# A hybrid decoder layer on 8 cores: the keys' projection with tokens as rows, 320 columns wide, their norm by rows and a turn, and four rotations at later places

## The chip, the cores and the metric

The kernel runs on the 8 cores of one Trainium2 chip as one program. The cores exchange nothing: each computes one block of 128 of the 512 tokens (core pair 0/1, 2/3, ...) and one half of the output's 2048 columns, so the weights' stream differs between the two cores of a pair in the order of columns alone. The metric is the device time in microseconds of the slowest core. Each core has TensorE (PE, matmuls, and PEld, its weight loads), VectorE (DVE), ScalarE (ACT), GpSimd (POOL) and SyncE (SP), which issues every DMA here.

## The reference, cut to what matters

```python
h = _modulate(_rms_norm(x, norm1_g), shift1, scale1)         # (512, 2048)
rq, rk, rv, rg, dq, dk, dv, iq, ik, iw = jnp.split(h @ w_in, offs, axis=-1)
rk = _xpos_rotate(rk.reshape(B, L, 8, 128), pos) * (HEAD_DIM ** -0.5)
...                                                           # retention on rq, rk, rv; gate rg
dk = _rms_norm(dk.reshape(B, L, 2, 128), k_norm_g)            # keys: 2 heads of 128
ik = _rms_norm(ik, idx_k_norm_g)                              # indexer's key: one of 64
...                                                           # top-128 by iq.ik, attention on dq, dk, dv
x = x + gate1 * (jnp.concatenate([y_ret, y_dsa], -1) @ w_out)
y = jnp.square(jax.nn.relu(h2 @ w_mlp1)) @ w_mlp2             # h2: norm and modulation of x
return x + gate2 * y
# _rms_norm(x, g): x * rsqrt(mean(x*x over the last axis) + 1e-6) * g
# _xpos_rotate: x1*cos - x2*sin, x1*sin + x2*cos on even and odd features
```

## The kernel before, in words

The work is a list of units, two of which share one transfer of weights. The phases are A (the retention's keys `rk`, 16 units), B1 (keys of attention and indexer), B2 and B3 (the two halves of the retention's values `rv`), B4 (the attention's values), C1 to C4 (indexer's queries, the retention's queries, the gate, the attention's queries), WO (output projection), M1 and M2 (the MLP). B1 to B4 have 8 units each, and a unit covers two of the 16 slices of 128 input features. Unit numbers run on: B1 is 16 to 23, B2 is 24 to 31, B3 is 32 to 39.

In A to C1 and in M1 and M2 a product of f32 precision is made of three fp32r products. ACT copies the raw weights of a unit into `w_hi` (four buffers), DVE subtracts that from the raw weights of a pair of units and leaves the rest as `w_lo` in place of the raw weights, and PE multiplies `w_hi` by both parts of `h` (line 928) and `w_lo` by the high part (line 931). PE's order for a pair of units u and u+1 is: the `w_hi` products of u, the extra work `slot(u)`, the `w_hi` products of u+1, the `w_lo` products of u and of u+1, then `slot(u+1)`. In A and B1 a slice of weights is the stationary operand and 512 tokens stream past it (`features`); from B2 on a block of 128 tokens of `h` is stationary and the weights stream (`tokens`).

The extra work hangs on unit numbers. PE does `slot(u)` in its place above. ACT and DVE run behind: ACT does the slots up to u-4 ahead of copying unit u, and DVE does those up to u-3 ahead of its subtraction for the pair u, u+1.

The weights come through a ring of eight buffers of 1 MB (`raw`, two more later on). SP issues the transfers in one fixed order and, ahead of each, waits until the buffer's last owner is done with: for weights until PE has used both units, for an "ada" piece until DVE has read it. These 88 ada pieces (1 MB each) are rows of the conditioning projection; DVE multiplies each by `c_rows` and sums it (line 672). Between the subtractions of two pairs DVE reads two or three ada pieces in B1 to B3, one in B4, and it takes all of this in one fixed order.

Ten ada pieces belong to each of B1, B2 and B3. The part around the change is this. After A, ACT copies eight banks of `rk` to `rkT`; DVE rotates them two at a time at the four places `ROTATE_AT` (six instructions, lines 719 to 724), and ACT sets the results into place at `PLACE_AT` (line 456). After B1, ACT copies three banks to `dkT` and squares them (line 468), PE sums the squares over features with a column of ones (line 1086, at `K_NORM_AT`), DVE adds eps (line 730), POOL takes the power -0.5 (line 637), PE spreads the 12 results over all partitions (line 1095, at `K_SPREAD_AT`), and DVE multiplies (line 735, `k_ready`). B3's first matmul waits for `k_ready`, since it reuses those banks.

Of the kernel before, what the change touches and what calls it, by code (L numbers as in the profile page):

```python
# [20 lines left out]
ALU = mybir.AluOpType  # L21
# [27 lines left out]
A_W, B1_W, B4_W = 1024, 384, 272  # L49
# [131 lines left out]
K_NORM_AT, K_SPREAD_AT = U_B2 + 1, U_B2 + 4  # L181
# [9 lines left out]
ROTATE_AT = [U_B1 + 1 + 2 * j_ for j_ in range(4)]  # L191
# [37 lines left out]
def build(nc, x_all, x_own, vecs, tables, rot_own, masks_in, stream, out):  # L229
# [34 lines left out]
    rot_all = at("rot_all", KR + 16 * KB, [P, 2, L])  # L264
    rstd1 = at("rstd1", KR + 20 * KB, [P, L])
    t1 = at("t1", KR + 22 * KB, [P, 2, L])
    scr = at("scr", KR + 28 * KB, [P, 2, L])
    scr_b, scr_c = at("scr_b", KR + 20 * KB, [P, L]), at("scr_c", KR + 26 * KB, [P, L])
    rotated = ((scr[:, 0, :], scr[:, 1, :]), (scr_b[:], scr_c[:]))
# [15 lines left out]
    def small(name, *shape):  # L285
# [53 lines left out]
    rk_taken, b1_taken, k_squared, k_summed, kms_ready, krstd_ready, krstd_spread, k_ready = (  # L339
        sem("rk_taken"), sem("b1_taken"), sem("k_squared"), sem("k_summed"), sem("kms_ready"), sem("krstd_ready"),  # L340
        sem("krstd_spread"), sem("k_ready"))
# [45 lines left out]
    with nc.Block() as block:  # L387

        @block.sync
        def _(sp):  # L390
# [5 lines left out]
            for n, item in enumerate(ISSUE):  # L396
# [13 lines left out]
                if n == 12:  # L410
                    sp.dma_start(rot_all[:], tables[:, P:P + 2 * L].rearrange("p (a n) -> p a n", a=2)).then_inc(const_landed, 16)
                    sp.dma_start(rotq[:], rot_own).then_inc(const_landed, 16)
# [12 lines left out]
        def _(act):  # L425
# [20 lines left out]
            def slot(u):  # L446
# [11 lines left out]
                if u == U_B2 - 1:  # L458
                    act.wait_ge(used, U_B2)
                    for f in range(3):  # L460
                        copy(dkT[:, f, :], bank[:, f, :], b1_taken)
                if u == U_B2:
                    for f in range(3):
                        need(act, k_summed, f - 1)
                        if f == 0:
                            act.wait_ge(b1_taken, 3)
                            act.wait_ge(h_ready, KT)
                        act.activation(t1[:, f % 2, :], dkT[:, f, :], ACT.Square).then_inc(k_squared, 1)
                if u == U_B3 - 1:
                    act.wait_ge(used, U_B3)  # L470
                    act.wait_ge(k_ready, 3)
                    act.wait_ge(rk_placed, 16)
                    for b, at_ in enumerate((4, 5, 6, 7)):
                        copy(rv[:, b, 0:512], bank[:, at_, :], rv_taken)
                if u == U_B4 - 1:
                    act.wait_ge(used, U_B4)
                    for b, at_ in enumerate((0, 1, 2, 3)):
                        copy(rv[:, b, 512:1024], bank[:, at_, :], rv_taken)
# [172 lines left out]
        def _(dve):  # L651
# [58 lines left out]
            def slot(u):  # L710
                if u in ROTATE_AT:
                    j = ROTATE_AT.index(u)
                    x1, x2_ = rkT[:, 2 * j, :], rkT[:, 2 * j + 1, :]
                    cos, sin = rot_all[:, 0, :], rot_all[:, 1, :]
                    ta, tb = rotated[j % 2]
                    dve.wait_ge(rk_taken, 2 * j + 2)
                    dve.wait_ge(const_landed, 64)
# [10 lines left out]
                if u == K_NORM_AT:  # L728
                    dve.wait_ge(k_summed, 3)
                    dve.tensor_scalar(ms_k[:], bank[:, 3, 0:3 * NB], 1.0 / P, EPS, ALU.mult, ALU.add).then_inc(kms_ready, 1)  # L730
# [149 lines left out]
            def add_x(kt):  # L880
                dve.wait_ge(x_squared, kt + 1)
                if kt == 0:
                    dve.tensor_copy(blocks(t1[:, 0, :]), x_in[:, :, HI, 0, :]).then_inc(x_added, 1)
                else:
                    dve.wait_ge(x_added, kt)
                    dve.tensor_tensor(blocks(t1[:, 0, :]), blocks(t1[:, 0, :]), x_in[:, :, HI, kt, :], ALU.add).then_inc(x_added, 1)
# [35 lines left out]
        def _(pe):  # L922
# [104 lines left out]
            def main(u, half_):  # L1027
# [9 lines left out]
                elif name == "B1":  # L1037
                    def free(f):
                        pe.wait_ge(rk_taken, f + 1)
# [305 lines left out]
```

## Time and profile before

| what | value |
|---|---|
| median of 3 runs | 870.99 us (864.22, 870.99, 872.37) |
| profiled execution, its own time | 863.81 us |
| span of the slowest core (core 4) in it | 862.0 us |
| span of the fastest core (core 1) | 852.9 us |
| PE, DVE, ACT, POOL busy on core 4 | 790.8, 636.7, 379.9, 14.1 us |
| bytes moved by DMA on core 4 | 273.06 MB, 317 GB/s on the mean |

The metric is some 1.8 us more than the slowest core's span, which is what lies around it. Busy shares are means over phases with different limits. The page's chain of what ended last reaches back only to 769 us, in M2, so the phases in question have to be read from the time lines of their engines. The granted clock of PE differs by core and by stretch, and so do the times at which the cores reach a phase.

### The profile page before, as it was taken

The numbers are of one execution on the slowest core, as the hardware profiler recorded it, in microseconds if no ns is written. First come the engines' busy times: TensorE is split into PE (matmuls) and PEld (weight loads), VectorE is DVE, ScalarE is ACT, GpSimd is POOL, SyncE is SP. The second block draws the span as 40 slices with busy tenths as digits, with TensorE's granted clock in tenths as the row PEclk, the third lists the DMA queues.
The fourth block names the chain that finished last, engine by engine and source line by source line (L and its number), as shares of the span: only waits on it lengthen the run. The fifth ranks groups of instructions, "written<-read, shape, count | busy, mean of one in ns | idle before, by whom it ended". The sixth has DMA issues, their size and how long they took to land. (4 is left out here: it accounts for less than half of the span.)

```text
span 862.0 us, 8408 instructions; the slowest of 8 cores (852.9 to 862.0 us)
## 1 busy us (share of the span) xinstructions
PE 790.8 (92%) x3208; PEld 593.6 (69%) x3208; DVE 636.7 (74%) x634; ACT 379.9 (44%) x510; POOL 14.1 (2%) x12
## 2 busy tenths in 40 slices
PE   2478889899999999999879999799999999999997
PEld 2456677688888897434545565488888888778885
DVE  4799899599887757588796333577766877778876
ACT  5112212434313036221202432467767777777764
POOL 0100000000100000000010000000000000000000
PEclk8588778788899999999999999988888888999999
DMA  8999999989999899999999999979996999999994
GB/s 271 345 320 339 342 344 333 309 253 308 317 332 316 292 319 339 343 346 341 330 346 346 342 323 344 313 250 316 314 317 227 299 319 318 333 343 343 346 329 165
DMA packets 40168, 273.06 MB, mean 317 GB/s; under 512 B 4288, under 2 KB 4672, under 8 KB 8256
## 3 DMA queue, kind: packets, MB, share of 16 engines
q1 hardware_dynamic: 40128, 272.53, 95.0%
q8 instruction: 25, 0.41, 0.2%
q14 instruction: 15, 0.12, 0.1%
HBM read 271.99 MB, written 0.52 MB: 316 GB/s over the span
## 5 line engine op out<-in xcount | busy, mean ns | idle before, releaser
L664 DVE TENSOR_TENSOR w_lo<-raw,w_hi 128x2048 fp32r<-128x2048 f32 (+2 forms) x122 | 271.7, 2240 | 98.0 <-ACT w_hi L427 97.5
L427 ACT ACTIVATE w_hi<-raw 128x1024 fp32r<-128x1024 f32 (+2 forms) x244 | 244.6, 1037 | 153.4 <-PE bank L928 130.2
L672 DVE CUSTOM_DVE_ANT_0 raw<-raw,c_rows 128x2048 f32<-128x2048 f32 x84 | 192.1, 2296 | 30.9 <-DMA raw<-stream 30.7
L928 PE MATMUL bank<-h,w_hi 128*128 128x512 f32 x352 | 104.7, 462 | 26.7 <-DVE h L700 17.7
L928 PEld LDWEIGHTS bank<-h,w_hi 128*128 128x128 f32 x352 | 80.7, 233 | 49.3 <-DVE h L700 28.2
L928 PE MATMUL bank<-w_hi,h_hi_t 128*128 128x512 f32 x256 | 109.0, 426 | 0.7 <-issue 0.7
L928 PE MATMUL bank<-w_hi,h_lo_t 128*128 128x512 f32 x256 | 108.1, 422 | 0.0
L928 PE MATMUL bank<-w_hi,h 128*128 128x512 f32 (+1 forms) x448 | 95.2, 369 | 0.0
L928 PEld LDWEIGHTS bank<-w_hi,h 128*128 128x128 f32 x448 | 78.4, 195 | 13.2
L991 PE MATMUL bank<-raw,h 128*128 128x512 f32 x160 | 74.7, 607 | 0.0
L931 PE MATMUL bank<-w_lo,h_hi_t 128*128 128x512 f32 x232 | 69.2, 425 | 2.7 <-DVE w_lo L664 2.7
L928 PEld LDWEIGHTS bank<-w_hi,h_hi_t 128*128 128x128 f32 x256 | 54.0, 211 | 11.4 <-issue 0.9
L928 PEld LDWEIGHTS bank<-w_hi,h_lo_t 128*128 128x128 f32 x256 | 54.0, 211 | 10.6
L931 PEld LDWEIGHTS bank<-w_lo,h_hi_t 128*128 128x128 f32 x232 | 48.1, 210 | 15.3 <-DVE w_lo L664 6.0
L991 PEld LDWEIGHTS bank<-raw,h 128*128 128x128 f32 x160 | 29.2, 194 | 34.2 <-issue 34.2
L928 PE MATMUL bank<-w_hi,mid_hi_t 128*128 128x512 f32 x128 | 49.9, 390 | 0.0
L928 PE MATMUL bank<-w_hi,mid_lo_t 128*128 128x512 f32 x128 | 49.8, 389 | 0.0
L931 PE MATMUL bank<-w_lo,h 128*128 128x512 f32 (+1 forms) x224 | 48.1, 363 | 1.4 <-DVE w_lo L664 1.4
L443 ACT ACTIVATE h<-x_in,mod 128x512 fp32r<-128x512 f32 x16 | 11.6, 724 | 85.1 <-DVE x_in L686 85.1
L931 PE MATMUL bank<-h,w_lo 128*128 128x512 f32 x176 | 47.2, 426 | 0.0
L931 PEld LDWEIGHTS bank<-w_lo,h 128*128 128x128 f32 x224 | 38.4, 190 | 8.5 <-DVE w_lo L664 2.3
L931 PEld LDWEIGHTS bank<-h,w_lo 128*128 128x128 f32 x176 | 37.5, 213 | 7.6
(163 smaller groups left out, 721.2 us busy)
## 6 DMA issues: line engine op xcount, KB each, us to landing
raw<-stream SPq DMA_DIRECT2D x230, 1024.0 KB, 10.2
raw_more<-stream SPq DMA_DIRECT2D x18, 1024.0 KB, 14.7
x_in<-x_all SPq DMA_DIRECT2D x4, 1024.0 KB, 11.3
raw<-stream SPq DMA_DIRECT2D x4, 768.0 KB, 6.8
raw<-stream SPq DMA_DIRECT2D x4, 544.0 KB, 7.0
piece<-x_own SPq DMA_DIRECT2D x1, 1024.0 KB, 11.7
rot_all<-tables SPq DMA_DIRECT2D x1, 512.0 KB, 14.3
piece_more<-masks_in SPq DMA_DIRECT2D x1, 512.0 KB, 6.8
```

Source lines behind the costliest of these rows:

```text
L427: act.activation(dst, src, ACT.Copy, **kw).then_inc(done, 1)
L443: act.activation(h[:, :, HI, kt, :], x_in[:, :, LO, kt, :], ACT.Identity, bias=mod[:, M_SH1 + kt:M_SH1 + kt + 1]).then_inc(h_hi, 1)
L664: dve.tensor_tensor(out_, in_, high, ALU.subtract).then_inc(lo_done, 1)
L672: dve.tensor_tensor_reduce(raw_slot(slot_), raw_slot(slot_), c_rows[:], 1.0, 0.0, ALU.mult, ALU.add, mod[:, ADA_COLS[i]:ADA_COLS[i] + 1]). ...
L928: last = pe.matmul(dst, a, b, start=start and n == 0, stop=False)
L931: return pe.matmul(dst, a, b, start=False, stop=stop)
L991: last = pe.matmul(bank[:, b, :], x, raw_slot(slot_)[:, first + 512 * i:first + 512 * i + 512], start=start, stop=stop)
```

## The change

B1 becomes token by token: a block of 128 tokens of `h` is stationary and 320 columns of weights stream past it (256 of the attention's keys and 64 of the indexer's, which stood there twice before), into four banks instead of three. ACT copies the result as rows into `k_nat`, in 12 instructions of 128 columns (the indexer's key doubled on the way), and squares each with a running sum over its columns. DVE adds eps, POOL takes the power as before, DVE multiplies the three `k_nat` tiles by their row factors at `K_SCALE_AT`, PE turns them (12 transposes) at `K_TURN_AT`, and ACT copies the turned banks to `dkT` with the gain. The sums by ones and the spread on PE are gone. The four rotations stand at the first and fourth unit of B2 and of B3 instead of at B1's second, fourth, sixth and eighth, with the two tables of cosines and sines in tiles of their own and in a transfer each.

```diff
-A_W, B1_W, B4_W = 1024, 384, 272
+A_W, B1_W, B4_W = 1024, 320, 272
-K_NORM_AT, K_SPREAD_AT = U_B2 + 1, U_B2 + 4
+K_NORM_AT, K_SCALE_AT, K_TURN_AT = U_B2 + 1, U_B2 + 3, U_B2 + 5
-ROTATE_AT = [U_B1 + 1 + 2 * j_ for j_ in range(4)]
+ROTATE_AT = [U_B2, U_B2 + 3, U_B3, U_B3 + 3]
...
# ACT
                 if u == U_B2 - 1:
                     act.wait_ge(used, U_B2)
-                    for f in range(3):
-                        copy(dkT[:, f, :], bank[:, f, :], b1_taken)
+                    act.wait_ge(h_ready, KT)
+                    for b in range(NB):
+                        for f in range(2):
+                            copy(k_nat[f][:, b, :], bank[:, b, P * f:P * f + P], b1_taken)
+                        copy(k_nat[2][:, b, :].rearrange("p (e n) -> p e n", e=2),
+                             bank[:, b, 2 * P:B1_W].unsqueeze(1).to_broadcast([P, 2, IDX_DIM]), b1_taken)
                 if u == U_B2:
+                    act.wait_ge(b1_taken, 3 * NB)
                     for f in range(3):
-                        need(act, k_summed, f - 1)
...
-                        act.activation(t1[:, f % 2, :], dkT[:, f, :], ACT.Square).then_inc(k_squared, 1)
+                        for b in range(NB):
+                            act.activation((scr_c, scr_d, x_sum)[f][:, P * b:P * b + P], k_nat[f][:, b, :], ACT.Square,
+                                           accum_out=ms_k[:, NB * f + b:NB * f + b + 1]).then_inc(k_squared, 1)
+                if u == K_TURN_AT:
+                    for f in range(3):
+                        act.wait_ge(k_turned, f + 1)
+                        copy(dkT[:, f, :], bank[:, f, :], k_ready, scale=vec[:, (V_KG, V_KG, V_IG)[f]:(V_KG, V_KG, V_IG)[f] + 1])
...
# DVE
-                if u == K_SPREAD_AT:
+                if u == K_SCALE_AT:
+                    dve.wait_ge(krstd_ready, 1)
                     for f in range(3):
-                        dve.wait_ge(krstd_spread, f + 1)
-                        gain = vec[:, V_KG:V_KG + 1] if f < 2 else vec[:, V_IG:V_IG + 1]
-                        dve.scalar_tensor_tensor(dkT[:, f, :], dkT[:, f, :], gain, bank[:, f, :], ALU.mult,
-                                                 ALU.mult).then_inc(k_ready, 1)
+                        dve.tensor_tensor(k_nat[f][:], k_nat[f][:], ms_k[:, NB * f:NB * f + NB].unsqueeze(2).to_broadcast([P, NB, P]),
+                                          ALU.mult).then_inc(k_scaled, 1)
...
# PE
-                        last = features(u, half_, kt, range(3), width * m, kt == 0, kt == KT - 1, free)
+                        last = tokens(u, half_, kt, (0, 1, 2, 3), width * m, (B1_W,) * NB, kt == 0, kt == KT - 1, free)
...
-                if u == K_NORM_AT:
+                if u == K_TURN_AT:
+                    pe.wait_ge(b1_taken, 3 * NB)
                     for f in range(3):
-                        pe.wait_ge(k_squared, f + 1)
-                        pe.wait_ge(rk_taken, 4)
+                        pe.wait_ge(k_scaled, f + 1)
                         for b in range(NB):
-                            last = pe.matmul(bank[:, 3, NB * f + b:NB * f + b + 1], t1[:, f % 2, P * b:P * b + P],
-                                             ones[:, 0:1], start=True, stop=True)
-                        last.then_inc(k_summed, 1)
-                if u == K_SPREAD_AT:
...
+                            last = turn(bank[:, f, P * b:P * b + P], k_nat[f][:, b, :])
+                        last.then_inc(k_turned, 1)
```

On PE, from B1's last pair of units to B2's fourth pair, this stands in a row before (x24 with 512 columns is one pair's `w_hi` products in B1, x32 one in B2):

```order
L928 MATMUL bank<-h,w_hi 128x512 x24
L931 MATMUL bank<-h,w_lo 128x512 x12
L928 MATMUL bank<-w_hi,h 128x512 x32
L931 MATMUL bank<-w_lo,h 128x512 x16
L1086 MATMUL bank<-ones,t_64 128x1 x12
L928 MATMUL bank<-w_hi,h 128x512 x32
L931 MATMUL bank<-w_lo,h 128x512 x16
L928 MATMUL bank<-w_hi,h 128x512 x16
L1095 MATMUL bank<-ident,ms_k 128x128 x12
L928 MATMUL bank<-w_hi,h 128x512 x16
L931 MATMUL bank<-w_lo,h 128x512 x16
```

And on PE in the same stretch after the change:

```order
L936 MATMUL bank<-w_hi,h 128x320 x32
L939 MATMUL bank<-w_lo,h 128x320 x16
L936 MATMUL bank<-w_hi,h 128x512 x32
L939 MATMUL bank<-w_lo,h 128x512 x16
L936 MATMUL bank<-w_hi,h 128x512 x32
L939 MATMUL bank<-w_lo,h 128x512 x16
L936 MATMUL bank<-w_hi,h 128x512 x32
L939 MATMUL bank<-w_lo,h 128x512 x16
L942 MATMUL bank<-ident,k_nat_65 128x128 x4
L942 MATMUL bank<-ident,k_nat_66 128x128 x4
L942 MATMUL bank<-ident,k_nat_67 128x128 x4
```

The work by ones behind B2's first pair and the spread inside its third are gone, and the transposes stand behind the third pair's `w_lo` products, ahead of the fourth pair.

On DVE, this stands before from B2's third subtraction to its fourth (an `ISA raw,mod` row reads one ada piece, the row behind it stores the sum; lines 691 and 694 finish columns of the modulation):

```order
L664 TENSOR_TENSOR w_lo<-raw,w_hi 128x2048
L672 ISA raw,mod<-raw,c_rows 128x2048
L672 ISA mod 128x1
L691 TENSOR_TENSOR mod<-mod,vec 128x8
L694 SCALAR_TENSOR_TENSOR gain_86<-mod,vec 128x16
L672 ISA raw,mod<-raw,c_rows 128x2048
L672 ISA mod 128x1
L672 ISA raw,mod<-raw,c_rows 128x2048
L672 ISA mod 128x1
L664 TENSOR_TENSOR w_lo<-raw,w_hi 128x2048
```

And on DVE after the change, from the last of those three ada pieces to the same fourth subtraction:

```order
L681 ISA raw,mod<-raw,c_rows 128x2048
L681 ISA mod 128x1
L728 TENSOR_TENSOR scr_c<-rkT,rot_sin 128x512
L729 TENSOR_TENSOR scr_d<-rkT,rot_sin 128x512
L730 TENSOR_TENSOR rkT<-rkT,rot_cos 128x512
L731 TENSOR_TENSOR rkT<-rkT,rot_cos 128x512
L732 TENSOR_TENSOR scr_c<-rkT,scr_c 128x512
L733 TENSOR_TENSOR scr_d<-rkT,scr_d 128x512
L743 TENSOR_TENSOR k_nat_65<-k_nat_65,ms_k 128x512
L743 TENSOR_TENSOR k_nat_66<-k_nat_66,ms_k 128x512
L743 TENSOR_TENSOR k_nat_67<-k_nat_67,ms_k 128x512
L673 TENSOR_TENSOR w_lo<-raw,w_hi 128x2048
```

The second rotation and the scaling of the keys stand behind the three ada pieces and ahead of the fourth pair's subtraction; the first rotation stands likewise behind two ada pieces and ahead of the third pair's, the other two ahead of B3's third and fourth pair's.

## Rows read from the trace of the kernel before

**Rows 1.** Spans and granted clock of two cores.
```profile
core 0: 855.6 us, clock 0.926
core 4: 862.0 us, clock 0.900
```
**Rows 2.** Busy time by stretch, core 4; columns: PE, PEld, DVE, ACT, POOL, clock, DMA.
```profile
167.00:205.50 38.50, 37.92 (x145) 31.62 (x146) 31.66 (x34) 15.97 (x24) 0.00 (x0) 0.81 0.88 277
205.50:249.00 43.50, 43.50 (x197) 36.93 (x196) 36.64 (x37) 15.37 (x21) 4.25 (x1) 0.87 0.98 318
349.50:400.00 50.50, 50.50 (x140) 20.53 (x140) 37.50 (x54) 13.07 (x25) 0.00 (x0) 1.00 1.00 342
```
**Rows 3.** PE in order of time, core 4: start, duration, instruction, idle before.
```profile
167.58 6.56 PE L928 MATMUL bank<-h,w_hi 128*128 128x512 f32 x24 [0.78 <-ACT rkT L427]
...
205.47 8.57 PE L928 MATMUL bank<-w_hi,h 128*128 128x512 f32 x32
...
218.08 3.24 PE L1086 MATMUL bank<-ones,t 128*128 128x1 f32 x24
221.18 9.95 PE L928 MATMUL bank<-w_hi,h 128*128 128x512 f32 x32
...
238.23 2.84 PE L1095 MATMUL bank<-ident,ms_k 128*128 128x128 f32 x24
...
248.19 7.42 PE L928 MATMUL bank<-w_hi,h 128*128 128x512 f32 x32
...
302.59 4.00 PE L928 MATMUL bank<-w_hi,h 128*128 128x256 f32 x32
...
352.98 1.04 PE L934 MATMUL bank<-ident,piece 128*128 128x128 f32 x8
...
552.69 3.46 PE L934 MATMUL bank<-ident,xn 128*128 128x128 f32 x16 [5.30 <-DVE xn L856]
```
**Rows 4.** What SP's DMA queue waited for, core 4, 167 to 300 us.
```profile
SPq L407 <- DVE mod L672: 112.7, 28, 8.4
SPq L407 <- PE bank L931: 2.1, 2, 1.8
```
**Rows 5.** DVE in order of time, core 4.
```profile
179.93 0.68 DVE L719 TENSOR_TENSOR scr<-rkT,rot_all 128x512 f32<-128x512 f32 x1
...
233.25 2.29 DVE L672 CUSTOM_DVE_ANT_0 raw<-raw,c_rows 128x2048 f32<-128x2048 f32 x1 [2.15 <-DMA raw<-stream]
...
241.43 2.29 DVE L664 TENSOR_TENSOR w_lo<-raw,w_hi 128x2048 fp32r<-128x2048 f32 x1
...
251.20 2.06 DVE L735 SCALAR_TENSOR_TENSOR dkT<-dkT,vec,bank 128x512 f32<-128x512 f32 x3
```
**Rows 6.** PE in order of time, core 0.
```profile
252.30 8.57 PE L928 MATMUL bank<-w_hi,h 128*128 128x512 f32 x32
...
312.77 4.00 PE L928 MATMUL bank<-w_hi,h 128*128 128x256 f32 x32
...
562.13 3.65 PE L934 MATMUL bank<-ident,xn 128*128 128x128 f32 x16 [5.29 <-DVE xn L856]
```
**Rows 7.** PE in order of time, core 3.
```profile
241.79 7.42 PE L928 MATMUL bank<-w_hi,h 128*128 128x512 f32 x32
...
296.51 3.75 PE L928 MATMUL bank<-w_hi,h 128*128 128x256 f32 x30
...
389.50 3.70 PE L991 MATMUL bank<-raw,h 128*128 128x512 f32 x8 [0.61 <-DMA raw<-stream]
...
549.22 3.41 PE L934 MATMUL bank<-ident,xn 128*128 128x128 f32 x16 [5.30 <-DVE xn L856]
```
**Rows 8.** Two stretches of core 4, columns as in group 2.
```profile
552.40:555.80 3.40, 3.11 (x15) 3.15 (x16) 2.46 (x8) 1.96 (x5) 0.00 (x0) 0.50 1.00 342
...
600.00:650.00 50.00, 49.53 (x196) 40.82 (x195) 35.60 (x20) 36.78 (x42) 0.00 (x0) 0.81 0.98 318
```
**Rows 9.** The second of them on core 0.
```profile
600.00:650.00 50.00, 48.09 (x219) 39.33 (x219) 40.78 (x22) 40.28 (x47) 0.00 (x0) 1.00 1.00 346
```

More of the change, by code:

```diff
@@ L262, in build @@
     dv = at("dv", KR + 38 * KB, [P, NB, KV * P])
-    rot_all = at("rot_all", KR + 16 * KB, [P, 2, L])
+    rot_cos, rot_sin = at("rot_cos", KR + 18 * KB, [P, L]), at("rot_sin", KR + 22 * KB, [P, L])
     rstd1 = at("rstd1", KR + 20 * KB, [P, L])
[L266 to L269, printed above, removed]
+    k_nat = [at(f"k_nat{i}", KR + (16 + 4 * i) * KB, [P, NB, P]) for i in range(3)]
+    x_sum = at("x_sum", KR + 28 * KB, [P, L])
+    scr_a, scr_b = at("scr_a", KR + 26 * KB, [P, L]), at("scr_b", KR + 30 * KB, [P, L])
+    scr_c, scr_d = at("scr_c", KR + 38 * KB, [P, L]), at("scr_d", KR + 40 * KB, [P, L])
+    rotated = ((scr_a[:], scr_b[:]), (scr_c[:], scr_d[:]))
     x2 = at("x2", KR, [P, D])
@@ L338, in build @@
     x_scaled, h_hi, h_ready, h32_ready = sem("x_scaled"), sem("h_hi"), sem("h_ready"), sem("h32_ready")
-    rk_taken, b1_taken, k_squared, k_summed, kms_ready, krstd_ready, krstd_spread, k_ready = (
-        sem("rk_taken"), sem("b1_taken"), sem("k_squared"), sem("k_summed"), sem("kms_ready"), sem("krstd_ready"),
-        sem("krstd_spread"), sem("k_ready"))
+    rk_taken, b1_taken, k_squared, kms_ready, krstd_ready, k_scaled, k_turned, k_ready = (
+        sem("rk_taken"), sem("b1_taken"), sem("k_squared"), sem("kms_ready"), sem("krstd_ready"), sem("k_scaled"),
+        sem("k_turned"), sem("k_ready"))
     rk_rotated, rk_placed = sem("rk_rotated"), sem("rk_placed")
@@ L476, in slot @@
                     act.wait_ge(used, U_B4)
+                    act.wait_ge(rk_placed, 16)
                     for b, at_ in enumerate((0, 1, 2, 3)):
@@ L1080, in slot @@
             def slot(u):
-                if u == K_NORM_AT:
+                if u == K_TURN_AT:
+                    pe.wait_ge(b1_taken, 3 * NB)
                     for f in range(3):
-                        pe.wait_ge(k_squared, f + 1)
-                        pe.wait_ge(rk_taken, 4)
+                        pe.wait_ge(k_scaled, f + 1)
                         for b in range(NB):
-                            last = pe.matmul(bank[:, 3, NB * f + b:NB * f + b + 1], t1[:, f % 2, P * b:P * b + P],
-                                             ones[:, 0:1], start=True, stop=True)
-                        last.then_inc(k_summed, 1)
-                if u == K_SPREAD_AT:
-                    pe.wait_ge(krstd_ready, 1)
-                    pe.wait_ge(b1_taken, 3)
-                    for f in range(3):
-                        for b in range(NB):
-                            col = ms_k[:, NB * f + b:NB * f + b + 1]
-                            last = pe.matmul(bank[:, f, P * b:P * b + P], col.to_broadcast([P, P]), ident[:],
-                                             start=True, stop=True)
-                        last.then_inc(krstd_spread, 1)
+                            last = turn(bank[:, f, P * b:P * b + P], k_nat[f][:, b, :])
+                        last.then_inc(k_turned, 1)
                 if u == IQ_TURN_AT:
@@ L1215, in _ @@
             for b in range(NB):
-                last = pe.matmul(bank[:, 6, b:b + 1], t1[:, 0, P * b:P * b + P], ones[:, 0:1], start=True, stop=True)
+                last = pe.matmul(bank[:, 6, b:b + 1], x_sum[:, P * b:P * b + P], ones[:, 0:1], start=True, stop=True)
             last.then_inc(x_summed, 1)
```

27 lines of the change are left out of this document (12 added, 15 removed).

## The prediction, made before the changed kernel had run

> **What bounds the kernel now.** I read first the spans of the cores: the slowest, core 4, stands 6.4 us behind core 0 [rows 1], so what counts is when a late core gets through. Then the table of busy time by stretch: from B1 to B3 PE on core 4 is busy nearly throughout, while the DMA engines are busy 0.88 to 0.98 of the time and move 277 to 318 GB/s, against 342 later, in C2, where their share is 1.00 [rows 2]. A reader could stop there and call it PE-bound. The waits of the DMA queue say more: between 167 and 300 us SP waited 112.7 us for DVE to have read an ada piece and 2.1 us for PE [rows 4]. So beside PE there runs a loop without it: DVE reads a piece, its buffer comes free, the next piece is issued and lands, and DVE waits for it (2.15 us ahead of one, [rows 5]). DVE's subtractions stand in the same queue. PE is the bound only where it is later than this loop.
>
> The time lines of three cores show how much that is worth. The five pairs of units from B2's last to B4 take core 4 54.40 us (248.19 to 302.59) [rows 3] and core 0, at a lower clock, 60.47 us [rows 6]. Core 3 is at B4 6.08 us ahead of core 4, but at M1's entry (the transposes of `xn`) only 3.47 us ahead: it had to wait for a transfer at 389.50 [rows 3, 7]. Core 0 came 10.18 us behind core 4 to B4 and 9.44 us behind it to M1's entry [rows 3, 6]. So coming earlier is worth 0.57 of itself for a core that is where core 4 is, and 0.93 for one as late as core 0. From M1's entry to the end core 4 takes 309.3 us (862.0 less 552.69) at a granted clock of 0.81 and core 0 takes 293.5 us at 1.00 [rows 1, 3, 6, 8, 9].
>
> **The change, PE's part.** B1 has 144 matmuls of 512 columns in 37.89 us (167.58 to 205.47), 0.263 us each at clock 0.81 [rows 2, 3]. It becomes 16 x 4 x 3 = 192 of 320 columns. The lower end is by columns, 0.164 us each, 31.6 us in all. For the upper end, B4's shape (260 columns on the mean) took 4.00/32 = 0.125 us against 7.42/32 = 0.232 us for 512, both at clock 1.00 [rows 3]; columns alone would make that 0.118, so 0.007 us a matmul is fixed, 1.4 us in all: 33.0 us. I take 32.3, nearer neither: a gain of 5.6 us. The sums by ones go (218.08 to 221.18, 3.10 us). So does the fall of PE's clock right behind them, to which I put the 1.38 us by which the next 32 matmuls are longer than the 32 at 205.47 (9.95 against 8.57). The spread goes (2.84 us). These sum to 12.9 us, so PE alone would be ready for the turn at 248.19 - 12.9 = 235.3. The 12 transposes cost 12/8 x 1.04 = 1.56 us by those in C2 [rows 3]; their bounds are that and half the spread's price, 1.42.
>
> At B1's start PE waited 0.78 us for the first bank that ACT empties [rows 3]; it now needs four banks sooner, which is 0 to 0.78 us for each of the other three, and the wait at the turn covers it. ACT's 24 small instructions in place of 6 larger ones cost some microseconds on an engine that is busy 15 of 43.5 us there [rows 2], and PE has split weights in four buffers; I put that at nothing, and at 2 us if the buffers run out. The .5 MB less of weights in B1 landed before B1 began; nothing. The second table is the same bytes in one issue more; nothing.
>
> **The change, DVE's part, on which the turn waits.** The added wait is PE's, for `k_scaled`, behind B2's third pair. Behind it stand on PE all products of B2's fourth pair and B3; ACT waits for the turned banks, and B3's first product waits for ACT's copies. DVE gets to the scaling only when it has read three ada pieces and done the second rotation behind the third subtraction. Before, that place in DVE's queue, where the fourth subtraction starts, was reached at 241.43 [rows 5]. Four terms move it:
>
> - The two rotations that came earlier in the queue in B1, and the two that follow them, are gone from there. Had the loop run without their delays in B1 at the 318 GB/s of B2's first half instead of 277, the 24.5 MB that core 4 moved from 167 to 249 us [rows 2] would take 77.0 instead of 82.0 us: 5.0 us earlier. The lower bound of this gain is 0 (pieces land as before), the upper is at 342 GB/s, 10.4 us. I take 5.0, the nearest row.
> - The first rotation, six instructions of 0.68 us [rows 5], 4.1 us, now stands ahead of a subtraction after which DVE waited 2.15 us: 2.0 us come out.
> - The second, 4.1 us, in full, since the scaling stands right behind it.
> - Three products of 512 columns, 2.06 us as line 735 took [rows 5].
>
> 241.43 - 5.0 + 2.0 + 4.1 + 2.1 = 244.6. The last four transposes end 0.5 us later, and PE goes on at 245.1. It has then stood idle for 244.6 - 235.3 = 9.3 us, less what overlaps the first turns, say 8. An idle time of 5.30 us ahead of M1's entry was followed by 3.4 us at a granted clock of 0.50, the 1.2 GHz level [rows 3, 8], while the transposes ran. I expect the same fall here: half of 3.4 us, 1.7 us lost. The Trainium skill, "TensorE: Matmul & The Clock Gate", part on the PE-mode transpose, has it that transposes don't count as a busy PE in the way that matmuls do. The eight transposes in C2, at 352.98 amid matmuls, lie in a stretch of clock 1.00 [rows 2, 3]; by the row 1.56 us of them cost nothing more, by the page the fall would last on, another 1.7 us, which is a rival below.
>
> So PE starts B2's fourth pair at 246.8 instead of 248.19 on core 4: of 12.9 us less work 1.4 us are left. The bounds are 237 (DVE in time) and 252 (no gain in B1). Core 0, where the same place on PE is 252.30 [rows 6], has its DVE 0 to 4.1 us behind core 4's, as its PE is; at 2 it would be there at 248.8, 3.5 us earlier; core 3 at about 246.5, 4.7 us later than its 241.79 [rows 7]. All cores wait for the same loop, so they come together.
>
> B3's two rotations delay the pieces behind them by up to 4.1 us each; PE has its own 10.9 us a pair there to cover the subtraction, and the transfers are behind by 0 to 4 us at B4. I take 1.
>
> **The sum.** Core 4: 1.4 x 0.57 = 0.8 us less, its execution 863.0. Core 3 reaches B4 at 301 and M1 at about 551.5 to 552, which with 309.3 is a span of 861, so no core overtakes by much. The profiled execution, 863.81, lies 7.2 us below the median of 870.99. A core as late as core 0 at M1's entry that then had core 4's 309.3 us would end at 562.13 + 309.3 = 871.4, about where two of the three runs lie, so I take the median for such a pattern of clocks. There 3.5 x 0.93 = 3.3 us come off: **868**, or 867.7 before rounding.
>
> **The rivals.**
>
> *PE's saving arrives.* Without rotations in B1, DVE is ahead and the scaled rows are there by 236. For it: DVE has 16 us less to do in B1 and its front. Against: the queue's waits are for DVE's reads, and DVE in turn waits for transfers. A core as late as core 0 then gains 12.9 - 1.6 = 11.3 us at the fourth pair, x 0.93 = 10.5: 860.5. A loop that is half as much better gives 864.
>
> *The loop gets slower, and the end later.* It decides if B3's two rotations, 8.2 us, land on DVE where it has no waits left: pieces are read and reissued later, and the transfers of C1 to C3, whose share is already 1.00 [rows 2], come later by that much on every core. With 8.2 us at B4 less 3.3: 871 + 4.9 = 876. For it: the waits on core 3's DMA at 389.50 [rows 7]. Against: DVE waited for transfers in B2 too.
>
> *The turn's clock fall is twice as long*, because the transposes behind an idle stretch don't end it, as they stood in the fall at M1's entry [rows 3, 8]: 1.7 us more, 869.3. This is where the rule named above would lead.
>
> *The change's saving is hidden anyway*: in C2 and C3 the transfers decide and M1's entry stays: 871.
>
> **How the numbers follow.** The forecast of a long wait at the turn and a small gain (865 to 870) has a chance of 0.45, PE's saving arriving 0.2 (857 to 865), the slower loop 0.13 (871 to 880), the longer fall 0.1, hidden anyway 0.12. Runs with the clocks of the profiled execution would give 863 in the forecast, too, which the range has to take in. Leaving out the fastest and slowest tenth: 859 to 875. About 1% is what a measurement of this kernel can tell from no change, 862.3 and 879.7. Below 862.3 lie most of the first rival and a little of the forecast: 0.22. Above 879.7 lies the worst of the second: 0.05. The rest is 0.73.
>
> **What would show it.** The changed profile should have B1 in about 32 us at clock 0.81 (28 at 1.00); on every core an idle PE of 5 to 10 us ahead of the transposes of `k_nat`, released by DVE's scaling, and a granted clock of 0.50 for some 3.4 us behind it; the scaling at 243 to 248 on DVE; B2's fourth pair at 245 to 249 on all cores, whatever their clock; SP's waits from 167 to 300 us still for DVE. No wait at the turn would prove the DVE part wrong; waits for `w_lo` in B3's last pairs, or longer ones for transfers in C2, the second rival.

## The result, and the profile after

| | median | lowest to highest | executions |
|---|---|---|---|
| before | 870.64 us | 854.55 to 875.59 | 10 |
| after | 883.62 us | 872.37 to 889.06 | 9 |

The ratio is 1.024 with a 95% interval of 1.0133 to 1.0348; it and the other ratios with an interval rest on executions in which neither die lagged behind the other at a lower clock, and those in which the four cores of one die stood near 0.80 are left out below where cores are counted. All other times are medians of all executions; these two are 1.015 apart. So the change made the kernel slower, by 1.3 to 3.5%, where 868 us and no change to speak of were forecast. The profiled execution took 884.72 us.

The cores of the profiled execution, span and mean granted clock; compare [rows 1]:

```profile
core 0: 851.3 us, clock 0.932
...
core 2: 840.0 us, clock 0.960
...
core 4: 879.0 us, clock 0.870
...
core 7: 882.9 us, clock 0.890
```

Core 0, whose clock pattern is that of before, became 4.3 us faster. Core 4 became 17.0 us slower, and its clock fell from 0.900 to 0.870. First B1 to B2's fourth pair on it, PE in order of time; this answers to [rows 3]:

```profile
167.81 5.93 PE L936 MATMUL bank<-w_hi,h 128*128 128x320 f32 x32 [0.78 <-ACT rkT L429]
...
199.82 8.57 PE L936 MATMUL bank<-w_hi,h 128*128 128x512 f32 x32
...
234.29 4.49 PE L939 MATMUL bank<-w_lo,h 128*128 128x512 f32 x16 [0.69 <-DVE w_lo L673]
246.03 2.79 PE L942 MATMUL bank<-ident,k_nat 128*128 128x128 f32 x12 [7.25 <-DVE k_nat L743]
...
311.79 4.49 PE L936 MATMUL bank<-w_hi,h 128*128 128x256 f32 x32
...
569.67 3.65 PE L942 MATMUL bank<-ident,xn 128*128 128x128 f32 x16 [5.29 <-DVE xn L864]
```

B1 takes 32.0 us, PE then waits 7.25 us at the turn, and so far core 4 is about where it was: B2's fourth pair starts at 248.48 against 248.19. Then it loses: B4 comes at 311.79 against 302.59, M1's entry at 569.67 against 552.69. The same row on core 0 [rows 6] shows the gain that was forecast:

```profile
308.92 3.28 PE L936 MATMUL bank<-w_hi,h 128*128 128x256 f32 x26
...
559.16 3.17 PE L942 MATMUL bank<-ident,xn 128*128 128x128 f32 x14 [5.29 <-DVE xn L864]
```

There B4 is 3.85 us earlier and M1's entry 2.97 us. DVE on core 4, and what SP's queue waited for there from 167 to 300 us, answering to [rows 5] and [rows 4]:

```profile
239.00 2.29 DVE L681 CUSTOM_DVE_ANT_0 raw<-raw,c_rows 128x2048 f32<-128x2048 f32 x1
...
245.20 1.89 DVE L743 TENSOR_TENSOR k_nat<-k_nat,ms_k 128x512 f32<-128x512 f32 x3
```

```profile
SPq L408 <- DVE mod L681: 117.7, 28, 9.4
SPq L408 <- PE bank L939: 2.8, 2, 2.4
```

The ada pieces end at 241.29, six rotation instructions follow, then the scaling: DVE makes PE wait, in the order forecast. What follows the wait is in the stretches of core 4; columns as in [rows 2] (PE, PEld, DVE, ACT, POOL, granted clock, DMA share, GB/s):

```profile
242.20:249.00 6.80, 2.97 (x13) 2.95 (x14) 6.70 (x9) 1.51 (x3) 0.00 (x0) 0.50 0.98 280
249.00:416.40 167.40, 166.75 (x644) 118.86 (x643) 114.11 (x115) 53.88 (x79) 0.00 (x0) 0.81 0.90 299
349.50:400.00 50.50, 50.50 (x141) 24.70 (x140) 29.11 (x27) 16.06 (x25) 0.00 (x0) 0.81 0.96 320
420.00:440.00 20.00, 20.00 (x83) 11.76 (x82) 16.52 (x29) 4.02 (x7) 0.00 (x0) 1.00 0.99 344
578.50:740.70 162.20, 160.39 (x633) 132.47 (x632) 115.82 (x59) 117.29 (x133) 0.00 (x0) 0.81 0.92 296
```

In the wait the clock falls to 0.50 (1.2 GHz). From 249.0 to 416.4 it is 0.81, where before the stretch of B3 to C3 ran at 1.00 (its part from 349.5 to 400 is in [rows 2]). PE is busy for 166.75 of 167.40 us and simply slower; at 420 to 440 it has 1.00 again. M1 has its own such stretch behind its own idle gap, in both kernels. Below, such a stretch of some 160 us is called long (core 4: 561 to 723 us before, 578.5 to 740.7 after). The first 30 us of the stretch on core 4 may still belong to its earlier one, which began at 117 (in e1 below the same core has 0.81 from 121 to 279 without a wait); on cores 6 and 7, which had no 0.81 ahead of the turn, the new one lasts from 254 to 418. From 300 to 400 us four of the eight cores are at 0.81 (4 to 7) and four at 1.00 (0 to 3); in the kernel before none is under 0.99 there.

### The profile page after: what moved, and what is told of

It is laid out like the page before. It is cut to its first block and busy times, and to the rows that moved or that the text cites. A ratio compares the mean times of both kernels' runs of the same rounds, so it can differ in the third digit from the quotient of the medians.

```text
span 882.9 us, 8464 instructions; the slowest of 8 cores (840.0 to 882.9 us)
## 1 busy us (share of the span) xinstructions
PE 792.8 (90%) x3220; PEld 593.6 (67%) x3220; DVE 635.1 (72%) x634; ACT 383.5 (43%) x543; POOL 14.1 (2%) x12
## 5 line engine op out<-in xcount | busy, mean ns | idle before, releaser
L936 PE MATMUL bank<-w_hi,h 128*128 128x512 f32 (+3 forms) x576 | 121.7, 371 | 0.8 <-ACT rkT L429 0.8
L936 PEld LDWEIGHTS bank<-w_hi,h 128*128 128x128 f32 x576 | 103.4, 207 | 15.5 <-issue 1.2
L936 PE MATMUL bank<-h,w_hi 128*128 128x512 f32 x256 | 73.2, 446 | 35.0 <-DVE h L709 26.2
L936 PEld LDWEIGHTS bank<-h,w_hi 128*128 128x128 f32 x256 | 54.9, 219 | 52.7 <-DVE h L709 36.5
L999 PE MATMUL bank<-raw,h 128*128 128x512 f32 x160 | 81.5, 653 | 0.0
L939 PE MATMUL bank<-w_lo,h 128*128 128x512 f32 (+3 forms) x288 | 65.5, 382 | 6.6 <-DVE w_lo L673 6.6
L939 PEld LDWEIGHTS bank<-w_lo,h 128*128 128x128 f32 x288 | 53.6, 213 | 15.6 <-DVE w_lo L673 8.1
L999 PEld LDWEIGHTS bank<-raw,h 128*128 128x128 f32 x160 | 31.4, 208 | 38.8 <-issue 38.7
L939 PE MATMUL bank<-w_lo,mid_hi_t 128*128 128x512 f32 x128 | 34.9, 394 | 2.1 <-DVE w_lo L673 2.1
L429 ACT ACTIVATE piece<-bank 128x512 f32<-128x512 f32 x22 | 12.5, 596 | 45.3 <-PE bank L942 19.8
```

Source lines behind the costliest of these rows:

```text
L429: act.activation(dst, src, ACT.Copy, **kw).then_inc(done, 1)
L936: last = pe.matmul(dst, a, b, start=start and n == 0, stop=False)
L939: return pe.matmul(dst, a, b, start=False, stop=stop)
L999: last = pe.matmul(bank[:, b, :], x, raw_slot(slot_)[:, first + 512 * i:first + 512 * i + 512], start=start, stop=stop)
```

## The experiments

The first theory: PE's idle time at the turn is followed by one more long stretch. The rivals: the new form of B1 or the rotations' new places bring it, whatever PE does at the turn; or the stretches fall by chance.

The chips differ, so each kernel is compared with the kernel before in the same set of runs:

| chip | how the low clock comes | before | kernels run beside it |
|---|---|---|---|
| I | long stretches | 863.57 | e1 869.03, e2 861.01, e3 889.38, e4 882.2 |
| II | many shorter stretches (half of them under 10 to 16 us), every core | 891.47 | e5 885.41, e6 886.25, e7 889.9, e8 892.07 |
| III | like II, one die lower | 911.61 | e9 903.89, e10 908.81, e11 908.78, e12 911.42 |
| IV | long stretches | 870.61 | f1 883.52, f2 869.03, f3 859.06 |
| V | long, two to three on most slow cores | 883.75 | f4 874.26, f5 883.56 |
| VI | long stretches | 869.88 | f6 868.27 |

**e1_turn_filled: the change, with PE kept busy in its wait.**

```diff
                 if u == K_TURN_AT:
                     pe.wait_ge(b1_taken, 3 * NB)
+                    for n in range(32):
+                        pe.matmul(blocks(bank[:, 3, :]), h[:, n % NB, HI, n % KT, :], h[:, :, HI, n % KT, :], start=True, stop=True)
```

> The changed kernel with 32 products of 512 columns into a free bank on PE ahead of the turn, so that PE works while the scaled keys are awaited; their results are not used. Theory 1 (the idle time of PE at the turn, on all cores at once, is followed by a further stretch of some 160 us at a granted clock of 0.81, from B2's end into C3): the stretch is gone on most cores and the time is 863 to 873 us, though PE goes on no earlier than now. Theory 2 (B1's new form and the work missing on PE bring the low clock, whatever PE does at the turn): the stretch stays, 880 to 886 us. Theory 3 (the low stretches fall by chance, and this series drew more of them): no difference from the changed kernel beyond chance, 870 to 886 us.

Measured 869.03 us, in the range that the first theory gave. PE on core 4, and three stretches of it:

```profile
238.11 8.57 PE L1092 MATMUL bank<-h 128*128 128x512 f32 x32
246.51 1.74 PE L942 MATMUL bank<-ident,k_nat 128*128 128x128 f32 x12
```

```profile
236.00:246.00 10.00, 10.00 (x40) 8.32 (x39) 9.90 (x14) 0.00 (x0) 0.00 (x0) 0.81 0.97 321
249.00:290.00 41.00, 41.00 (x164) 34.09 (x163) 32.88 (x32) 14.94 (x21) 0.00 (x0) 0.86 0.86 273
300.00:400.00 100.00, 98.57 (x442) 64.87 (x441) 69.75 (x73) 34.84 (x53) 0.00 (x0) 1.00 0.99 334
```

The transposes come as late as in the change (246.51 against 246.03), all else of the change is there, and no core has a long stretch that begins behind the turn: on core 4 the earlier one ends at 279 and the clock is 1.00 after it, up to M1. A mean clock of 0.88 or less stood on 2 of 48 cores, against 34 of 104 after the change (13 executions have their cores on record); two cores of a pair go together, so by executions it is 1 of 6 against 12 of 13. This speaks against the new form of B1 and the rotations as the cause, but the changed kernel itself did not run on chip I; e3 and e4, and f1 and f2, are compared on one chip each.

**e2_no_wait: two rotations back in B1, the turn amid the fourth pair.**

```diff
-K_NORM_AT, K_SCALE_AT, K_TURN_AT = U_B2 + 1, U_B2 + 3, U_B2 + 5
-ROTATE_AT = [U_B2, U_B2 + 3, U_B3, U_B3 + 3]
+K_NORM_AT, K_SCALE_AT, K_TURN_AT = U_B2 + 1, U_B2 + 3, U_B2 + 6
+ROTATE_AT = [U_B1 + 1, U_B1 + 3, U_B3, U_B3 + 3]
```

> The changed kernel with two rotations back in B1 (its second and fourth unit) and the turn one unit later, between the two high products of B2's fourth pair, so that the scaled keys are there when PE comes. Theory 1: no idle time of over 2 us at the turn, no stretch at 0.81 that begins within 10 us of it, and 858 to 868 us. Theory 2: the wait goes, the stretch stays, 872 to 882 us. Theory 3: anything from 855 to 880 us, with low stretches that begin without regard to the turn.

Measured 861.01 us, in the range expected, with waits of at most 1.8 us at the turn (1.32 on core 4). No core of 32 had 0.88 or less, and no long stretch began behind the turn.

**e3_before_idle and e4_before_busy: the kernel before, held up at one place in two ways.** Ahead of B2's fourth pair PE either waits for two more powers on POOL, or does 36 products that nobody uses.

```diff
+                if u == U_B2 + 5:                  # e3
+                    pe.wait_ge(idle_step, 2)
...
+                if u == U_B2 + 5:                  # e4
+                    pe.wait_ge(kms_ready, 1)
+                    for n in range(36):
+                        pe.matmul(blocks(bank[:, 3, :]), h[:, n % NB, HI, n % KT, :], h[:, :, HI, n % KT, :], start=True, stop=True)
```

> The kernel before, with PE made idle for 8.5 us behind B2's third pair (it waits for two more powers of -0.5 on GpSimd, whose result is not used), and nothing of the change. Theory 1: a further stretch at 0.81 begins within some 10 us of that idle time on several cores, and the time is 880 to 892 us. Theory 2: no further stretch; 8.5 us times 0.57 to 0.93 more than before, 875 to 879 us. Theory 3: as theory 2.

> The kernel before, with 36 products of 512 columns into a free bank on PE at the place where the other kernel is idle (8.2 us at a clock of 1.00, 9.5 at 0.81; results not used). Theory 1: the same delay as by the idle time but no further stretch at 0.81 behind it: 875 to 879 us, some 10 us less than with the idle time. Theories 2 and 3: the same as with the idle time, 875 to 879 us.

Measured 889.38 us idle, in the range that the first theory gave, and 882.2 us busy. The idle kernel on core 4, PE in order of time and by stretch:

```profile
249.61 10.28 PE L933 MATMUL bank<-w_hi,h 128*128 128x512 f32 x32 [5.60 <-POOL idle_t L639]
```

```profile
244.00:249.60 5.60, 0.01 (x1) 0.00 (x0) 3.10 (x4) 0.00 (x0) 5.32 (x2) 0.91 0.99 364
249.60:255.00 5.40, 5.39 (x13) 4.23 (x14) 5.40 (x6) 0.00 (x0) 0.00 (x0) 0.50 0.96 300
255.00:260.00 5.00, 5.00 (x23) 4.08 (x22) 4.54 (x4) 1.06 (x1) 0.00 (x0) 0.96 0.96 324
260.00:420.00 160.00, 159.35 (x614) 112.25 (x613) 96.70 (x97) 43.99 (x64) 0.00 (x0) 0.81 0.87 289
```

And the busy one on core 0:

```profile
251.20:260.70 9.50, 9.50 (x38) 7.85 (x38) 8.39 (x8) 0.00 (x0) 0.00 (x0) 0.81 0.98 323
...
300.00:400.00 100.00, 98.57 (x469) 69.83 (x468) 62.07 (x53) 35.34 (x53) 0.00 (x0) 1.00 0.93 311
```

With nothing of the change in it, an idle time of 5.60 us is followed by 0.50, a short time near full clock and 0.81 from 260 to 420. Six of eight cores have this in that profile; with PE held up just as late, but busy, none. Of 48 cores 16 had 0.88 or less when idle (5 of 6 executions), none of 24 when busy (3 executions), and none in 6 executions of the kernel before on this chip. The busy kernel still lost 18.6 us, more than its products' 9.5 and more than the 875 to 879 us expected, so the two medians are 7.2 us apart and not some 10: it adds no long stretch in B3 to C3, but slow cores come later to M1's own. How much of that is which was not taken apart.

**e5 to e8, on chip II, and e9 to e12, on chip III.** e5 keeps the rotations where the change puts them; DVE does the scaling ahead of the rotation in the same slot, and the turn is one unit later. e6 is e2 with M1's entry filled, e7 is e2 with the turn back at the change's place, e8 is the changed kernel. e9, e10, e11 and e12 are e5, e5 with M1's entry filled, e7 and the changed kernel.

```diff
                 if u in ROTATE_AT:                 # e5: ahead of this line on DVE
+                if u == K_SCALE_AT:  (the block of the scaling, moved up)
-K_NORM_AT, K_SCALE_AT, K_TURN_AT = U_B2 + 1, U_B2 + 3, U_B2 + 5
+K_NORM_AT, K_SCALE_AT, K_TURN_AT = U_B2 + 1, U_B2 + 3, U_B2 + 6
...
                 if u == U_M1 - 1:                  # e6, e10, f3: 12; f4, f5: 6
+                    pe.wait_ge(x2_ready, 2)
+                    for n in range(12):
+                        pe.matmul(bank[:, 2, :], ident[:], x2[:, 0:512], start=True, stop=True)
```

> Rotations stay spread over B2 and B3 as in the change. The scaling of the keys' rows stands ahead of the second rotation in DVE's order, and the turn stands one unit later, amid the fourth pair of B2. By the first theory (PE's idle time at the turn is followed by an extra stretch of some 160 us at 0.81) PE waits under 2 us here, no core has a stretch at 0.81 that begins behind the turn, and the median is 858 to 864, within 3 us of the kernel with two rotations back in B1 and the same later turn. If the rotations' new places in B2 and B3 cost time themselves, the median stays at 875 or more, without a wait at the turn. If the low stretches come by chance, cores at a mean clock of 0.87 are as frequent as after the change.

> Two rotations back in B1 and the turn one unit later, as in the kernel without the wait, and 12 products of 512 columns (of x2 by the identity, into a bank that M1 overwrites) in the 5.3 us in which PE stands idle ahead of M1's transposes. If idle time of PE brings the stretches at 0.81, those that begin behind M1's entry become rare: most cores have a mean clock of 0.93 or 0.96, and the median is 846 to 852, against 861 without the filling. If the stretches in M1 come from M1's own load, the clocks stay and the median is 859 to 864. The half-clock fall at the transposes should go in either case, worth 1 to 2 us.

> The first two rotations are back in B1, the turn stays where the change put it (behind the third pair of B2). PE is ready for it at 235 to 236, the scaling comes at 241 to 242: a wait of 5 to 6.5 us instead of 7.25. By the first theory the wait still brings the extra stretch on part of the cores: some cores at a mean clock of 0.87, and a median of 872 to 884. If the rotations' new places were the cause, the median is 858 to 864 as in the kernel that has them back and the turn later.

> The changed kernel itself, on the same chip as the other three. Expected by the first theory: a slowest core at a mean clock of 0.87 in nearly every execution and a median of 880 to 886; compared at equal mean clock, a core with one stretch (0.93) or two (0.90) is at most 5 us off the same core class of the kernel before, and not slower by the 13 us of the medians. If chance sets the number of stretches, the median falls anywhere from 865 to 886.

Against before: e5 0.9933 [0.9916, 0.9949], e6 0.995 [0.9935, 0.9965], e7 0.9979 [0.9965, 0.9993], e8 1.0007 [0.999, 1.0024]. All four expectations missed their ranges: they had taken it that the low clock comes as on chip I, and it doesn't here. The changed kernel on its core 4:

```profile
235.00:256.00 21.00, 13.75 (x55) 11.50 (x55) 19.59 (x21) 6.48 (x9) 0.00 (x0) 0.74 0.87 303
300.00:400.00 100.00, 99.35 (x420) 68.02 (x419) 60.37 (x55) 34.28 (x51) 0.00 (x0) 0.86 0.94 311
600.00:700.00 100.00, 98.76 (x411) 80.93 (x411) 76.26 (x40) 76.10 (x88) 0.00 (x0) 0.88 0.92 306
```

e5 on the same core, which did not wait at the turn:

```profile
235.00:256.00 21.00, 21.00 (x94) 17.38 (x93) 18.07 (x20) 10.11 (x15) 0.00 (x0) 0.92 0.84 307
300.00:400.00 100.00, 99.35 (x387) 63.51 (x386) 68.01 (x73) 32.05 (x47) 0.00 (x0) 0.84 0.99 336
```

Both are at 0.84 to 0.86 from 300 to 400 us, with a wait or without, and the mean clocks of all cores are alike (0.855 to 0.868 with, 0.857 to 0.874 without, in these two profiles). Where the low clock comes anyway, the wait brings no more of it that shows, and the change is worth nothing; the 3 us forecast for it would be 0.996, outside the interval. The form without the wait is 6.7 us faster (e8 less e5).

> The kernel with the scaling ahead of the second rotation and the turn one unit later, once more, for a chip on which the low clock comes in long stretches (some 160 us). Where it does, the theory that PE's idle time at the turn brings one of them expects no stretch that begins behind the turn, at most two stretches on a core (0.90 or more) and a median 5 to 13 us below that of the kernel before the edit of the change's own form. Where the low clock comes in many short stretches on every core, as in the last four runs, 0.990 to 0.996 of before, as there (0.9933). If the rotations' places matter by themselves, the number of long stretches is that of the change.

> The same, with 12 products of x2 by the identity in PE's idle 5.3 us ahead of M1's transposes. With long stretches: if idle time brings them, those that begin behind M1's entry become rare and the median is 8 to 14 us below that of the same kernel without the filling; if M1's load brings them, the two agree within 3 us. With short stretches on every core: 1 to 3 us below it, from the transposes at full clock alone.

> Two rotations back in B1, the turn at the change's place; the wait was 3.45 us on core 4 in its first run. With long stretches: by the theory of the idle time, cores at 0.87 in part of the executions and a median between that of the scaling-first kernel and that of the change; by the theory that the rotations' places matter, the median of the scaling-first kernel or below. With short stretches: 0.996 to 1.000 of before, as in its first run (0.9979).

> The changed kernel again, as control on the same chip. With long stretches: three of them on the slowest core (0.87) in most executions and a ratio to before of 1.015 to 1.03, as in its first measurement. With short stretches on every core: 0.998 to 1.003 of before, as in its second.

On chip III one die stood at 0.81 to 0.84 in every execution of every kernel. The medians are 903.89, 908.81, 908.78 and 911.42 us against 911.61. It is chip II's picture again, as expected: the changed kernel as before, the one without the wait 7.7 us less. e10 missed: 1 to 3 us under e9 were expected and it came out 4.9 us over it, so filling M1's entry with 12 products cost time here.

**f1 to f3: the three that matter, side by side on a chip with long stretches.** f1 is the changed kernel, f2 is e5, f3 is f2 with the 12 products at M1's entry.

> The changed kernel as control. With long stretches: three of them (0.87) on the slowest core of most executions, 1.015 to 1.03 of before. With short stretches on every core: 0.998 to 1.003 of before.

> Scaling ahead of the second rotation, turn one unit later, rotations as in the change. With long stretches, by the theory of the idle time: no more than two on a core (0.90) in most executions, a median 855 to 864 and under before. By the theory that the rotations' new places or the new form of B1 bring the low clock: the changed kernel's clocks and 875 or more. With short stretches: 0.990 to 0.995 of before, as in two earlier runs (0.9933; 903.89 against 911.61).

> The same with M1's entry filled by 12 products. With long stretches: 8 to 14 us under the form without the filling if an idle gap brings them there too, and few cores with a stretch that begins behind M1's entry; within 3 us if M1's load brings them. With short stretches: 3 to 5 us over the form without the filling, as on the last chip (908.81 against 903.89).

Measured 883.52, 869.03 and 859.06 us against 870.61. Core 6 in the stretches from 300 to 400 and 600 to 700 us, in f1:

```profile
245.00:252.00 7.00, 4.11 (x19) 3.88 (x19) 6.93 (x9) 2.65 (x4) 0.00 (x0) 0.76 1.02 310
300.00:400.00 100.00, 99.36 (x421) 70.11 (x421) 57.99 (x49) 33.61 (x50) 0.00 (x0) 0.81 0.92 312
600.00:700.00 100.00, 99.06 (x391) 81.59 (x390) 72.88 (x38) 73.27 (x84) 0.00 (x0) 0.81 0.94 295
```

In f2:

```profile
245.00:252.00 7.00, 6.01 (x26) 4.63 (x26) 6.93 (x7) 5.17 (x8) 0.00 (x0) 1.00 0.89 275
300.00:400.00 100.00, 97.07 (x428) 61.69 (x426) 72.06 (x77) 35.35 (x54) 0.00 (x0) 1.00 1.00 338
600.00:700.00 100.00, 99.06 (x387) 81.49 (x386) 71.22 (x37) 72.39 (x83) 0.00 (x0) 0.81 0.90 293
```

And in f3, where the 12 products took 10.46 us:

```profile
300.00:400.00 100.00, 98.04 (x427) 63.22 (x427) 70.44 (x71) 34.53 (x52) 0.00 (x0) 0.98 0.97 329
600.00:700.00 100.00, 96.19 (x436) 78.68 (x436) 81.84 (x43) 79.69 (x92) 0.00 (x0) 1.00 0.97 332
```

The wait at the turn takes the first low stretch with it, the gap at M1's entry the second. In f1's profile six of eight cores have a long stretch behind the turn, in f2's and f3's none. Core 4 of f1 idled 6.21 us at the turn and went on at 1.00, so the gap makes the stretch likely, not certain. Nor does a fall to 0.50 on single cores suffice: in f3 cores 0 and 3 were at 0.50 from 250 to 254 behind waits of 1.87 us, and no long stretch followed. Cores with 0.91 or less: 20 of 40, 8 of 40, none of 32. The rotations' new places and B1's new form are in all three, so on this chip the wait is what brings the stretch. f1 and f3 came out as expected, f3 although M1 started some 5 us late behind its filling; f2 had the clocks expected of it, but missed the 855 to 864 us and is only 1.6 us under the kernel before.

**f4 and f5: six products at M1's entry, with the change's better form and in the kernel before.**

> The form without the wait, with 6 products instead of 12 at M1's entry: these took 10.46 us, twice the gap of 5.3, so 6 take 5.2. With long stretches: 859.06 less about 5, so 852 to 856, and 0.98 of before. With many short stretches on every core: 0.989 to 0.994 of before (the clock's share isn't to be had there).

> The kernel before with only these 6 products. With long stretches, by the theory that idle gaps bring them: hardly a core at 0.90, and 855 to 862, 0.983 to 0.993 of before. If M1's load brings them: within 3 us of before. With short stretches: 0.997 to 1.000 of before.

Measured 874.26 and 883.56 us against 883.75. Both missed: f4 is at 0.989 where 852 to 856 us and 0.98 were expected, f5 at 0.9962, interval 0.9874 to 1.0049, where 0.983 to 0.993 was. In f4's profile one pair, cores 0 and 1, has a long stretch from 544 on, which begins ahead of M1's entry and its filling at 550.6. In f5's profile no long stretch begins right behind M1's entry, but cores 6 and 7 have one from 423 to 582 and cores 4 and 5 one from 596 to 755. On core 7 a wait of 2.58 us (up to 410.90) and a fall to 0.50 (411.9 to 415.3) stand ahead of it; on core 6 PE waits 1.2 us at most, and cores 4 and 5 have no wait over 1 us in the 40 us before theirs. So on this chip filling that gap moved the stretches more than it took them away, and f3's 10 us are not a rule.

**f6_turn_ones: which side of standing still.** The changed kernel with 30 products of ones by ones in the wait, 6.86 us.

```diff
                     pe.wait_ge(b1_taken, 3 * NB)
+                    for n in range(30):
+                        pe.matmul(bank[:, 3, 0:P], ones[:], ones[:], start=True, stop=True)
```

> The changed kernel with 30 products of ones by ones, 128 columns each, on PE in the wait at the turn, by the spread's price (2.84 us for 12) 7.1 us. PE stays busy, as with the 32 products of h by h that removed the extra stretch, but hardly switches. On a chip with long stretches: if it is PE's idle time, or the fall to 0.50 that goes with it, that brings the stretch, the median is 862 to 872, as with the products of h. If it is the drop of load in the array and its return on all cores, cores at 0.87 appear as in the changed kernel and the median is 878 or more. With many short stretches on every core: 0.998 to 1.003 of before, and nothing is settled.

Measured 868.27 us against 869.88, ratio 1.005 [0.9954, 1.0146], no core of 40 at 0.88 or less. In the profile no core has a long stretch that begins at the turn (one pair has one from 340 to 500). So products of ones did here what products of `h` did on chip I, which speaks for PE's standing still and against the drop of load in the array. The changed kernel did not run on this chip as control, and the kernel before had three long stretches on two of 72 cores only, so this is an indication and not shown.

## Why the prediction was wrong, step by step

- **B1 and the work removed**: 32.3 us forecast, 32.0 measured. Right.
- **PE ready for the turn**: 235.3 forecast, 238.78 measured on core 4, since 0.81 lasted to 242 there (the stretch began later, at 117, where the kernel before had it from 68 to 231).
- **DVE's queue**: the end of the scaling was put at 244.6 and is 247.1 (245.20 + 1.89). The term "5.0 us earlier" for the loop without rotations in B1 came to 2.2: the second rotation starts at 241.21, right behind the three pieces, and 241.43 - 2.2 + 2.0 is 241.2. The terms for rotation and scaling were right (4.0 and 1.9).
- **The wait and the start of B2's fourth pair**: 8 us idle forecast, 7.25 measured; 246.8, 248.8 and 246.5 for cores 4, 0 and 3, measured 248.48, 247.28 and 245.63. Within 1.7 us, but the length of the wait is right by luck in part: PE came 3.5 us late and DVE 2.5 us late, and the two cancel.
- **The fall to 0.50**: 3.4 us forecast, 6.8 measured on core 4, and it began in the wait (242.2 to 249.0). PE worked in the last 2.97 us of it, and half of that is 1.5 us against the 1.7 forecast; on core 2 it worked 5.8 us at 0.50 (240.8 to 246.6), so 2.9 us, near the third rival's 3.4.
- **What it is worth at a fixed clock pattern**: 3.5 us at the fourth pair and 3.3 at M1's entry for core 0; its fourth pair is 5.02, its B4 3.85 and its M1 entry 2.97 us earlier. Right for that core. On chips II and III, where the pattern doesn't hang on the wait, the 3 us did not come: 1.0007, and 911.42 against 911.61, which is the number of the fourth rival, though the form without the wait shows a gain (0.9933) that the wait eats up.
- **Two readings in the sum**: core 3's lost lead was put to a transfer at 389.50, where its row has a wait of 0.61 us; its trace has longer ones behind that, 1.27 us at 395.87 for a transfer and 2.64 us at 406.55 for DVE, so the factor 0.57 is not the price of that transfer. And 871.4 is a core's span; as a time it is some 1.8 us more. Neither makes the miss.
- **The step that failed** is "so I take the median for such a pattern of clocks". The sum carried the pattern of low stretches over from the kernel before, [rows 2] with 1.00 in C2 included, into a kernel with a new idle time in B2 on all cores. One more stretch cost 13 to 17 us: of the 104 cores of 13 executions the median span is 850.4 us at a mean clock of 0.92 to 0.945, 867.1 at 0.88 to 0.91 and 880.5 at 0.855 to 0.88. The hint stood in the rows: 0.50 ahead of M1, then 0.81 on core 4 from 600 to 650 [rows 8], behind the idle gap of 5.30 us [rows 3]; core 0 had the same gap and 1.00 there [rows 6, 9], so the rows showed that it could happen and not how often. The prediction used that gap for the price of 3.4 us at 0.50 alone.

The other rivals don't describe it: the price of the longer fall (1.7 us) leaves the stretch out, no transfer decided in C2 (DMA share 0.96 at 349.5 to 400, with PE busy throughout), and PE's saving did not arrive.

From 249.0 to 416.4 the row of core 4 shows 0.81. The Trainium skill, "TensorE: Matmul & The Clock Gate", Part 1, has a peak-current limiter that takes a whole die to 13/16 of the clock once three of its cores run dense matmuls, and holds it there while the load lasts. The trace agrees in the level: 13/16 is 0.8125. It does not agree in the rest, and the measurement decides: in f1's profile cores 4 and 5 are at 0.954 and 0.960 and cores 6 and 7 of the same die at 0.887, and the stretch of core 4 after the change ended at 416.4 with PE still busy (20.00 of 20.00 us from 420 to 440). That all cores restart together behind the turn may be why the gap counts; no run here let a part of the cores idle, so that stays open, as does why the long stretches end, and what began those at 340 (f6), 544 (f4) and 596 (f5). What is shown is that the wait brings one; by what means is not.

## What to carry to other kernels

An idle gap of the matmul engine is not only its own length: on chips that still have full clock to lose, a gap of 6 to 8 us on all cores cost 13 us, in another phase. So price a new wait by the clock behind it, read the granted clock of every core in the phases after the edit, and put the waiting step one unit later, or the work it waits for ahead of what need not come first; here moving the scaling ahead of a rotation and the turn by one unit made the change 6.7 to 14.5 us faster and was never slower than the kernel before. Compare forms on one chip, since the chips differ by more (863 to 911 us for the kernel before) than the change.

## What the hardware showed beyond that

- Three chips of the six had the kernel before at 863.57 to 870.61 us, others at 883.75, 891.47 and 911.61. On the chips with 891.47 and 911.61 the low clock came in many shorter stretches on every core (24 to 32 in e8's profile).
- Pairs of cores (0/1, 2/3, 4/5, 6/7) have their low stretches together, and two pairs of a die may differ for the whole run (0.960 and 0.887 in f1's profile).
- In B1 a product of 320 columns took 0.1667 us at 0.81 (192 in 32.0 us), 0.63 of one with 512 (0.263, [rows 3]); by columns alone it would be 0.625.
